# Two steps of a gated delta-rule scan: the triangular inverse is applied to keys and values outside the chain

**Trace summary.** One profiled execution on the slowest core, in us unless ns is written; L12 is line 12 of the kernel. 1 busy time (PEld: TensorE's weight loads), 2 busy tenths in 40 slices (PEclk: granted clock), 3 DMA queues, 4 the chain that ended last, 5 costly groups with the idle time before them and its releaser, 6 DMA issues. The chain is left out here.

```text
span 1055.0 us, 19222 instructions; the slowest of 8 cores (1049.5 to 1055.0 us)
## 1 busy us (share of the span) xinstructions
PE 979.3 (93%) x7350; PEld 866.5 (82%) x7350; DVE 649.7 (62%) x1365; ACT 503.1 (48%) x1094; POOL 293.9 (28%) x386
## 2 busy tenths in 40 slices
PE   2698999999999999999898989988999999999996
PEld 0395989999898998988777978876888489999995
DVE  1496566675756656536797777766575455555554
ACT  1435254443525525256635988585622344444442
POOL 0161405134050532204116825786620000000000
PEclk9998999999999999999999999999998999999998
DMA  8933434626254361628744543211173714445531
GB/s 272 323 124 85 161 93 153 201 72 199 61 191 130 125 208 56 233 106 282 219 124 126 163 142 102 61 62 45 37 220 121 238 40 180 180 183 187 192 118 41
DMA packets 56109, 154.41 MB, mean 146 GB/s; under 512 B 6705, under 2 KB 34129, under 8 KB 47698
## 3 DMA queue, kind: packets, MB, share of 16 engines
q1 hardware_dynamic: 56018, 153.18, 44.8%
HBM read 123.92 MB, written 29.25 MB: 145 GB/s over the span
## 5 line engine op out<-in xcount | busy, mean ns | idle before, releaser
L520 PE MATMUL acc<-h_hi_r,first_r 128*128 128x256 f32 x640 | 119.7, 287 | 6.5 <-DVE h_lo_r L810 6.0
L684 ACT ACTIVATE ytmp<-ytmp 128x512 f32<-128x512 f32 x38 | 24.0, 632 | 176.4 <-DVE ytmp L891 176.3
L520 PEld LDWEIGHTS acc<-h_hi_r,first_r 128*128 128x128 f32 x640 | 102.1, 195 | 6.9 <-DVE h_lo_r L810 6.1
L529 PE MATMUL acc<-w_hi_r,h_hi_r 128*128 128x512 f32 (+1 forms) x296 | 105.5, 356 | 0.0
L529 PE MATMUL acc<-w_hi_r,h_lo_r 128*128 128x512 f32 (+1 forms) x296 | 103.5, 350 | 0.0
L529 PE MATMUL acc<-w_lo_r,h_hi_r 128*128 128x512 f32 (+1 forms) x296 | 103.1, 348 | 0.0
L2797 PE MATMUL ga<-h_hi,gu_hi 128*128 128x256 f32 x352 | 99.6, 283 | 0.7 <-DVE h_lo_r L2955 0.7
L1039 POOL TENSOR_TENSOR sq<-ytmp 128x512 f32<-128x512 f32 x20 | 24.5, 1227 | 269.6 <-ACT ytmp L684 269.6
L2797 PE MATMUL ga<-h_lo_r,gu_hi 128*128 128x256 f32 x352 | 99.6, 283 | 0.0
L2797 PE MATMUL ga<-h_hi,first_r 128*128 128x256 f32 x352 | 99.6, 283 | 0.0
L520 PE MATMUL acc<-h_lo_r,first_r 128*128 128x256 f32 x320 | 91.4, 286 | 0.0
(11 more groups left out here) (392 smaller groups left out, 2542.3 us busy)
## 6 DMA issues: line engine op xcount, KB each, us to landing
records<-recb SPq DMA_DIRECT2D x9, 2832.0 KB, 15.9
first<-w_gate_up SPq DMA_DIRECT2D x22, 1024.0 KB, 5.9
mod_w<-w_mod_rest SPq DMA_DIRECT2D x128, 128.0 KB, 2.2
wd<-w_down SPq DMA_DIRECT2D x22, 512.0 KB, 3.7
w_lo<-w_piece SPq DMA_DIRECT2D x4, 2048.0 KB, 14.8
xt<-x_chain_t SPq DMA_DIRECT2D x7, 1024.0 KB, 8.1
rin_even<-records SPq DMA_DIRECT2D x12, 512.0 KB, 3.7
first<-records SPq DMA_DIRECT2D x22, 256.0 KB, 5.2
```

Of the source, the lines that this page charges most:

```text
L520: mm = pe.matmul(a[:, c * BT:(c + 1) * BT], w[:, k, at], h[:, k, :], start=k == 0 and n == 0, stop=k == KD - 1 and n == 2)
L529: mm = pe.matmul(a[:, 0:GROUP_COLS[g]], h[:, k, tok], w[:, k, :], start=k == 0 and n == 0, stop=k == KD - 1 and n == 2)
L684: act.activation(y, y, ACT.Silu).then_inc(silu_done, 1)
```

**Timings so far.**

| what | value |
|---|---|
| time, median of 3 runs | 1058.54 us (1057.8 to 1060.92) |
| profiled execution | 1056.87 us, span 1055.0 us on the slowest core (1049.5 to 1055.0) |
| granted TensorE clock | 0.987 (slowest core), 0.983 to 0.987 on all |
| busy, share of the span | TensorE 93%, weight load 82%, VectorE 62%, ScalarE 48%, GpSimd 28% |
| GpSimd busy in slices 25 to 31 of 40 (26.4 us each) | 5, 7, 8, 6, 6, 2, 0 tenths |
| costliest lines | L520 (projections), L2797 (feed-forward), L529 (projections) |

**Reference program.**

```python
def gated_delta_chunked(q, k, v, beta, g, state0):       # chunks of tokens, 4 heads, 128 x 128 states
    ...
    lower = jnp.where(strict, jnp.einsum('bhnid,bhnjd->bhnij', kb, k) * decay, 0.0)
    system = lower + jnp.eye(c, dtype=q.dtype)
    rhs = jnp.concatenate([v * beta[..., None], kb * jnp.exp(gc)[..., None]], axis=-1)
    sol = lax.linalg.triangular_solve(system, rhs, left_side=True, lower=True)
    u, w = sol[..., :dv], sol[..., dv:]
    ...
    def step(s, xs):
        u_n, w_n, qd_n, kd_n, qk_n, gl_n = xs
        v_new = u_n - jnp.einsum('bhck,bhkv->bhcv', w_n, s)
        o_n = jnp.einsum('bhck,bhkv->bhcv', qd_n, s) + jnp.einsum('bhij,bhjv->bhiv', qk_n, v_new)
        s = s * gl_n[..., None, None] + jnp.einsum('bhck,bhcv->bhkv', kd_n, v_new)
        return s, o_n
```

**Change tried.** For steps 7 and 8 (`FOLDED`) the inverse is applied to the decayed keys (`folded_keys`, copied into the key ring by `copy_w`) and to the values (`folded_values`, scaled in place by `scaled_values`) as soon as it is there. In the chain, `state_k` then reads the folded keys and `folded_v` forms the new values in one VectorE pass; `solve`, `residual` and `new_v` are gone for these two steps. The lists of TensorE, ScalarE and VectorE are rearranged around steps 6 to 9, and some `keep_going` calls are dropped or changed.

```diff
--- before.py
+++ after.py
@@ -1064,6 +1064,7 @@
 SUB = 32
 RING = 7
 GROUPS = [(0, 1, 2), (3, 4, 5), (6, 7, 8), (9, 10)]
+FOLDED = (OWN_STEP - 2, OWN_STEP - 1)
 TURNED_AROUND = (2, 3, OWN_STEP, OWN_STEP + 1)
 AHEAD = 6
 SOLVES = 2 * (SUB - 1)
@@ -1197,6 +1198,7 @@
             pair, ("eg_full", "eg_done", "ql_zero", "ql_done", "kl_done", "sc_zero", "sc_full", "sc_done", "ob_full", "ob_done", "sub_full", "bs_done"))
         pick_done, turned_a, saved_a, saved_b, turned_b = sem("pick_done"), sem("turned_a"), sem("saved_a"), sem("saved_b"), sem("turned_b")
         z_done = sem("z_done")
+        wt_full, wt_out, fv_done = map(pair, ("wt_full", "wt_out", "fv_done"))
         block = ctx.enter_context(nc.Block())
 
         both = lambda f, *a: [f(d, *a) for d in dirs]
@@ -1473,6 +1475,8 @@
                     pe.wait_ge(s_done[d], n)
                     if n == OWN_STEP:
                         pe.wait_ge(saved_a, n - 1)
+                if n in FOLDED:
+                    pe.wait_ge(wt_out[d], FOLDED.index(n) + 1)
                 s = state_of_a(n, d)
                 four(CH[d], lambda h: kT(d, n, h), lambda h: s[:, h, :]).then_inc(ks_full[d], 1)
 
@@ -1487,6 +1491,22 @@
                 if is_own(n):
                     pe.wait_ge(qs_out[d], n - OWN_STEP + 1)
                 four(CH[d], lambda h: invT[d][n % 2][:, h, :], lambda h: resid[d][:, h, :]).then_inc(z_full[d], 1)
+
+            def folded_keys(d, n):
+
+                i = FOLDED.index(n)
+                pe.wait_ge(r_done[d], n + 1)
+                pe.wait_ge(y5_done[d], n + 1)
+                pe.wait_ge(sys_done[d], STEPS)
+                wait(pe, fv_done[d], i)
+                four(KK[d], lambda h: resid[d][:, h, :], lambda h: invT[d][n % 2][:, h, :]).then_inc(wt_full[d], 1)
+
+            def folded_values(d, n):
+
+                i = FOLDED.index(n)
+                pe.wait_ge(wt_out[d], i + 1)
+                pe.wait_ge(rec_in[d][n % 2], 16 * (n // 2 + 1))
+                four(KK[d], lambda h: invT[d][n % 2][:, h, :], lambda h: value(d, n, h)).then_inc(z_full[d], 1)
 
             def update_a(d, n):
                 pe.wait_ge(rec_in[d][n % 2], 16 * (n // 2 + 1))
@@ -1512,7 +1532,7 @@
                     else:
                         pe.wait_ge(eg_done[d], 3 * i + p)
                 elif p == 0:
-                    pe.wait_ge(sys_done[d], STEPS)
+                    pe.wait_ge(fv_done[d], len(FOLDED))
                 elif p == 1:
                     pe.wait_ge(y5_done[d], STEPS)
                 else:
@@ -1739,50 +1759,48 @@
             state_k(1, 6)
             level_t4(1, 7)
             level_y5(0, 7)
+            level_t4(0, 8)
             solve(1, 6)
-            level_t4(0, 8)
+            level_xy4(1, 7)
+            folded_keys(0, 7)
             update_a(1, 6)
-            level_xy4(1, 7)
             level_xy4(0, 8)
             level_t5(1, 7)
+            folded_values(0, 7)
             level_t5(0, 8)
+            level_y5(1, 7)
             state_k(0, 7)
-            keep_going(KK[0], P, 7)
-            level_y5(1, 7)
-            solve(0, 7)
+            folded_keys(1, 7)
+            level_y5(0, 8)
             level_t4(1, 8)
-            level_y5(0, 8)
             update_a(0, 7)
+            folded_values(1, 7)
+            folded_keys(0, 8)
             level_xy4(1, 8)
             state_k(1, 7)
+            folded_values(0, 8)
             level_t5(1, 8)
+            update_a(1, 7)
             level_y5(1, 8)
-            solve(1, 7)
             exponents(1, 9, 1)
-            update_a(1, 7)
+            state_k(0, 8)
+            folded_keys(1, 8)
+            exponents(0, 9, 1)
+            update_a(0, 8)
+            folded_values(1, 8)
             exponents(1, 9, 2)
+            state_k(1, 8)
+            exponents(0, 9, 2)
             exponents(1, 10, 0)
-            exponents(0, 9, 1)
-            state_k(0, 8)
-            exponents(0, 9, 2)
             exponents(0, 10, 0)
-            keep_going(CH[1], P, 10)
-            solve(0, 8)
-            level_t4(0, 9)
-            update_a(0, 8)
-            level_t4(1, 9)
-            level_xy4(0, 9)
-            state_k(1, 8)
-            level_xy4(1, 9)
+            update_a(1, 8)
+            keep_going(CH[0], P, 10)
+            both(level_t4, 9)
+            both(level_xy4, 9)
             both(level_t5, 9)
-            solve(1, 8)
-            keep_going(CH[0], P, 3)
-            update_a(1, 8)
             level_y5(1, 9)
-            keep_going(CH[0], P, 6)
             level_t4(1, 10)
             level_y5(0, 9)
-            keep_going(CH[0], P, 2)
             state_k(0, 9)
             level_xy4(1, 10)
             state_k(1, 9)
@@ -1933,6 +1951,11 @@
                 e = direction(m, d)
                 act.wait_ge(y5_full[d], m + 1)
                 copy(invT[d][m % 2][low_half(e), :, high_half(e)], iv(d, back, 2 * P)).then_inc(y5_done[d], 1)
+
+            def copy_w(d, n):
+                act.wait_ge(wt_full[d], FOLDED.index(n) + 1)
+                act.wait_ge(kk_full[d], STEPS)
+                act.activation(kring[d][:, ring(n), :], KK[d][:, :], ACT.Copy).then_inc(wt_out[d], 1)
 
             def pick_back(n):
 
@@ -2121,16 +2144,19 @@
             copy_t4(0, 8)
             pick_back(6)
             copy_x4(1, 7)
+            copy_w(0, 7)
             copy_y4(1, 7)
+            copy_t5(1, 7)
             copy_x4(0, 8)
             copy_y4(0, 8)
             spread(1, 8)
-            copy_t5(1, 7)
+            copy_y5(1, 7)
             copy_t5(0, 8)
-            copy_y5(1, 7)
+            copy_w(1, 7)
             copy_t4(1, 8)
             copy_y5(0, 8)
             pick_back(7)
+            copy_w(0, 8)
             copy_y4(1, 8)
             copy_x4(1, 8)
             copy_t5(1, 8)
@@ -2138,12 +2164,13 @@
             exponentials_g(0, 9, 0)
             copy_y5(1, 8)
             exponentials_g(1, 9, 1)
+            copy_w(1, 8)
+            exponentials_g(0, 9, 1)
+            pick_back(8)
             exponentials_g(1, 9, 2)
-            exponentials_g(0, 9, 1)
             exponentials_g(0, 9, 2)
             both(spread, 9)
             copy_t4(0, 9)
-            pick_back(8)
             copy_t4(1, 9)
             copy_y4(0, 9)
             both(copy_x4, 9)
@@ -2307,6 +2334,27 @@
                     ins = dve.scalar_tensor_tensor(out=resid[d][:, h, :], in0=CH[d][:, h * P:(h + 1) * P], scalar=e[:, h:h + 1],
                                                    in1=value(d, n, h), op0=ALU.mult, op1=ALU.subtract)
                 ins.then_inc(r_done[d], 1)
+
+            def scaled_keys(d, n):
+                dve.wait_ge(z_full[d], n)
+                dve.wait_ge(esm_done[d], n + 1)
+                dve.wait_ge(rec_in[d][n % 2], 16 * (n // 2 + 1))
+                dve.tensor_tensor(resid[d][:, :, :], tail_of(d, n)[:, 0:512].rearrange("p (h n) -> p h n", h=HA),
+                                  lanes(e_of(d, n)[:, 0:HA], P), ALU.mult).then_inc(r_done[d], 1)
+
+            def scaled_values(d, n):
+                dve.wait_ge(z_full[d], n + 1)
+                dve.wait_ge(nbd_done[d], n + 1)
+                dve.tensor_tensor(tail_of(d, n)[:, 512:1024].rearrange("p (h n) -> p h n", h=HA), by_head(KK[d]),
+                                  lanes(nbd[d][:, ring(n), :], P), ALU.mult).then_inc(fv_done[d], 1)
+
+            def folded_v(d, n):
+                dve.wait_ge(ks_full[d], n + 1)
+                dve.wait_ge(fv_done[d], FOLDED.index(n) + 1)
+                for h in range(HA):
+                    ins = dve.scalar_tensor_tensor(out=v_dec[d][:, h, :], in0=CH[d][:, h * P:(h + 1) * P],
+                                                   scalar=nbd[d][:, ring(n), h:h + 1], in1=value(d, n, h), op0=ALU.mult, op1=ALU.subtract)
+                ins.then_inc(vd_done[d], 1)
 
             def new_v(d, n):
                 dve.wait_ge(z_full[d], n + 1)
@@ -2512,32 +2560,35 @@
             decayed_products(0, 10)
             residual(0, 6)
             new_v(0, 6)
+            scaled_keys(0, 7)
             new_state_a(0, 6)
             residual(1, 6)
             new_v(1, 6)
+            scaled_keys(1, 7)
             new_state_a(1, 6)
             turn_a(6)
+            scaled_values(0, 7)
+            folded_v(0, 7)
+            scaled_keys(0, 8)
             clear_scores(0)
-            residual(0, 7)
-            new_v(0, 7)
             new_state_a(0, 7)
-            residual(1, 7)
-            clear_scores(1)
-            new_v(1, 7)
-            zero_inverse(9)
+            scaled_values(1, 7)
+            folded_v(1, 7)
+            scaled_keys(1, 8)
             new_state_a(1, 7)
             turn_a(7)
+            scaled_values(0, 8)
+            folded_v(0, 8)
+            clear_scores(1)
+            zero_inverse(9)
+            new_state_a(0, 8)
+            scaled_values(1, 8)
+            folded_v(1, 8)
             turn_solved(3)
-            residual(0, 8)
-            decayed_keys(0, 9)
-            new_v(0, 8)
```

(7 more changed lines are left out.)

**Estimate beforehand.** Step 9's inverse string (GpSimd's end, ScalarE's 16.5 us) was taken as the floor, best gain about 1.5 us. Transposes about 6 us later, about 1.5 given back: sum +4.5 us; predicted 1062.5 us, range 1056.5 to 1067.5.

**Outcome.** The edit cost 0.99% of the run time.

| | before | after |
|---|---|---|
| time, median of 5 runs each | 1058.57 us | 1070.68 us |
| ratio, 95% interval | | 1.0099 (1.007 to 1.0128) |
| profiled execution | 1056.87 us, span 1055.0 us | 1069.46 us, span 1067.3 us |
| granted clock, mean of the slowest core | 0.987 | 0.978 |
| busy: TensorE, VectorE, ScalarE, GpSimd (us) | 979.3, 649.7, 503.1, 293.9 | 982.9, 657.0, 505.4, 294.6 |

The kernel is 12.1 us slower by the medians. Busy times grew by 0.7 to 7.3 us an engine, so most of it is waiting. Medians are of all runs and ratios leave disturbed ones out, so the two can differ a little.

What follows compares the result with a forecast made beforehand.

Steps and rivals of the forecast that it cites:

- step 6's order: End of step 6, TensorE: level of step 8 before lane 1's solve, folded keys before the update; step 7 opens 3 to 4 us late.
- the clock: TensorE: fewer filler matmuls could leave a lower granted clock, which would add time; no size given.
- the other string is a floor: Inverse for steps 9 and 10: GpSimd's end stays, ScalarE's 16.5 us lose one copy; best gain about 1.5 us.
- The rival of links of about 9 us a step: Steps 7 and 8: fold ends before 728.54 us, nothing slips, about 1057 us; faster given chance 0.15.
- the 13 to 14 of the prediction's sum: Step 7: takes 13 to 14 us, with folds waiting in TensorE's and ScalarE's queues; step 8 opens near 729 us.
- The step that missed: VectorE, step 8: lane 1's fold pass, ahead of the transposes, ends near 735 us; transposes slip about 6 us from 728.54.
- the 1.5 us given back: Between transposes and step 9's product: the moved copy and turn give back about 1.5 us.

**Why the kernel became slower, and what the prediction had right and wrong.**

The change took one TensorE and one VectorE pass out of each link of steps 7 and 8, and was forecast at 1062.5 us (1056.5 to 1067.5) from 1058.5. It took 1070.68 us, ratio 1.0099 (1.007 to 1.0128). The direction was right, the size was not. Times below that are "behind the common event" count from the start of the transposes for steps 6 to 8, which the change leaves alone, and are medians of the 8 cores of one execution unless a core is named.

**Main cause.** Step 9 needs its own inverse, which is made by a string of work across GpSimd, VectorE, ScalarE and TensorE, apart from the scan (the chain of steps through the running state). The new lists put links of the scan ahead of that string in three engines' orders: VectorE's transposes behind lane 1's fold pass of step 8 (`folded_v`, which forms the new values), ScalarE's spreads behind copies and exponentials that wait for step 8's products, TensorE's levels behind lane 1's update. GpSimd ended almost as early as before (on the slowest cores 47.2 us behind the common event, against 46.7), but the transposes started 9.2 us later (55.9 against 46.7) and step 9 8.9 us later (76.9 against 68.0); that is most of the 11.0 us lost behind the event. By the Trainium skill, PSUM — Partial Sum Buffer, section Engine vs sequencer instructions, the queues of ScalarE, VectorE and GpSimd are strict first in, first out, and TensorE's matmuls start in program order; the traces agree: the transposes had had their data for 8.7 us and ran in the slot behind the fold pass.

With the string put ahead in all lists, step 6's order put back, 14 filler matmuls more and every folding pass kept, the kernel took 1059.41 us, ratio 1.0027 (1.0015 to 1.0039), and 7.8 of the 11.0 us came back. The order, and the half clock that came with it, are therefore most of the cost; a run with 36 fillers alone puts the clock's share at about 2 us. How much each single move gives was not separated.

Of the 3.2 us that stay, 1.5 are lost by step 9's opening and go with the folding passes: a new VectorE pass on two SBUF operands (`scaled_keys`) runs four times beside GpSimd's substitution, whose operations took 36.6 us in all instead of 35.1. GpSimd ends at 48.1 us instead of 46.6, and the transposes start right behind it. What the other 1.7 us are was not separated.

**Right: the shorter scan earns nothing.** The prediction said that the scan gets shorter and that the other string is a floor. From the opening of step 7 to the turn of step 8 the scan took 35.4 us before (711.08 to 746.48) and 26.7 us after (718.43 to 745.10) on the slowest cores, 8.7 us less, and it reached that turn 3.7 us earlier behind the common event although it opened 5.0 us later. None of it shows, and the kernel with the string freed is still no faster than the one before. The rival of links of about 9 us a step, with 1057 us, did not come: step 7 took 14.4 us from its opening to that of step 8, a little above the 13 to 14 of the prediction's sum.

**Right, but for the clock: step 6's order.** The prediction said that the first level of step 8's inverse, ahead of lane 1's solve, and the folded keys ahead of the update would open step 7 3 to 4 us late. It was 4.9 us on the median. The granted clock parts the cores: on the two where it stayed at 1.00 step 7 opened 3.5 us late, as forecast. On the other six it fell to half around lane 1's solve and the folded keys (0.68 granted from 712.21 to 715.21 us on the slowest core, after TensorE had been busy for 0.96 of 3 us), and they opened 4.9 us late and more; the two latest (6.1 and 6.3 us) had already opened step 6 1.2 to 1.4 us late. The clock cost some 1.4 us here, which the sum did not have. Putting that order back kept the clock at 1.00 and gave 2.6 us; the other 2.3 us remain with the folding products and the levels that still stand ahead of step 7's product.

**The step that missed: how late the transposes come.** The prediction had the cause right, lane 1's fold pass ahead of them in VectorE's list, but put the delay at about 6 us, and it measured 9.2. Step 8 opened 3.0 us late and the fold pass ended 7.3 us behind that opening; the prediction had the opening near 1.6 us late and the pass about 6 us behind it. The half clock above is 1.4 us of this: on the two cores without it step 8 opened 1.7 us late, as forecast, and the transposes slipped by 7.8 us. The rest is the way to the end of that pass, which the prediction had too short. It is the term of the sum that was mis-sized most.

**Also missed: the 1.5 us given back.** A moved copy and turn were to shorten the way from the transposes to step 9. It took 21.0 us, against 21.3 before, so 0.3 us came back; the moved copy is only 0.72 us long. On this stretch TensorE ran at half clock (0.50 to 0.54 granted from 748 to 764 us on the slowest core, after 0.88 us busy in 4), where the kernel before had it at 1.00 with matmuls of the scan and fillers in between. The prediction named the clock and left it out of the sum. With 36 more fillers the clock stayed at 1.00, and cores that opened step 7 alike ended 1.6 to 2.5 us earlier, though the times of that kernel do not show it (1069.06 us, ratio 1.0111, 1.0081 to 1.0141). The way from the transposes to step 9 was then still 20.6 us: ScalarE waited 1.16 to 1.19 us for a memset that stands in VectorE's list behind products slowed by GpSimd. The 1.7 us more between the opening of step 9 and the feed-forward stage went with it: in the kernel with 36 more fillers that stretch was 55.3 us on the median, as before (55.2), against 56.9. By the Trainium skill, TensorE: Matmul & The Clock Gate, section What's actually happening, the gate follows how busy the array has recently been; that kernel agrees: its clock stayed at 1.00 where TensorE had been kept busy.

**Sum.** Forecast: +6 for the transposes, -1.5 given back, +4.5 in all (which from 1058.5 is 1063.0; 1062.5 was stated). Measured behind the common event: +9.2 for the transposes, 0.3 given back by step 9's opening, then +1.7 and +0.4, which the sum did not have: 11.0. The misses are 3.2, 1.2 and 2.1 us.

**What fell of our own reasoning.** That VectorE's order was the one cause was tried first and failed: with the transposes alone put forward they ran 6.8 us earlier, and step 9 opened some 3.5 us later, 1071.74 us and ratio 1.0154 (1.0134 to 1.0174). The delay had only moved to ScalarE, whose spread waited 9.0 us behind exponentials, and the transposes had pushed the scan's next product back by 5.6 us. With step 6's order put back as well it was 1068.53 us, ratio 1.0127 (1.0106 to 1.0147). That the folding passes cost nothing does not hold either: with the string ahead in every list, 1.5 us still go with them.

**What to carry to other kernels.**

When two strings of work share in-order engines, find the one that sets the next meeting point, and give it the earlier slot in every list that it passes through; here the earlier slot on one engine alone only moved the wait to the next list, and step 9 opened later. A link made shorter earns only as far as the other string allows: here 8.7 us of scan were won and none was paid out. Count also the idle time that a shorter string leaves on TensorE, since the half clock behind it lengthened the matmuls of the string that did matter (2.08 us instead of 1.13 for the product that opens step 9). And price a new VectorE pass on two SBUF operands also by what runs beside it on GpSimd.

**What the runs showed of the hardware that was not expected.**

The half clock went on long behind the thinnest stretch: TensorE was busy for 0.88 of 4 us at 744 to 748 us, and the granted clock was 0.50 to 0.54 until 764, with TensorE busy for 1.9 to 4.0 of each 4 us. What in these 16 us kept it down was not separated.

VectorE's products of two SBUF operands stretched when GpSimd multiplied beside them. The tile view of the same instructions, first in the changed kernel (GpSimd busy) and then in the kernel before (GpSimd idle there); duration min/median/max in ns:

```profile
L2403 DVE TENSOR_TENSOR sring<-h_lo,sring x4: 1073/1346/1618, 748.1 to 753.0; 128x384 f32<-128x384 f32 x4
L2404 DVE TENSOR_TENSOR sring<-h_lo,first x2: 1478/1480/1481, 750.6 to 754.6; 128x256 f32<-128x256 f32 x2
```

```profile
L2355 DVE TENSOR_TENSOR sring<-h_lo,sring x4: 535/543/550, 733.3 to 735.7; 128x384 f32<-128x384 f32 x4
L2356 DVE TENSOR_TENSOR sring<-h_lo,first x2: 405/410/415, 734.2 to 736.2; 128x256 f32<-128x256 f32 x2
```

The same passes took 2.5 and 3.6 times as long. In the changed kernel it cost little, since VectorE then idled 6.59 us until step 9's product; with the clock kept at 1.00 by fillers, the memset behind these passes held ScalarE by 1.16 to 1.19 us. It goes the other way too: an operation of GpSimd's substitution on 128x240 took 1.02 us beside a VectorE pass on two SBUF operands, and 0.69 us without one. By the Trainium skill, SBUF — State Buffer, section Who interferes with whom, a VectorE instruction with two SBUF inputs contends with a GpSimd instruction that reads SBUF; the trace agrees.
